# The final normalisation moved under the last two expert blocks

**Profiler page.** How to read it: one execution, slowest core, us unless ns; L and a number is a source line. 1 busy time by engine, 2 the same in 40 slices (tenths; PEclk the granted TensorE clock), 3 DMA queues, 4 the chain that set the end, 5 groups by cost and what they waited for, 6 DMA issues and landing times.

```text
span 1573.1 us, 32663 instructions
## 1 busy us (share of the span) xinstructions
PE 1479.4 (94%) x13888; PEld 936.6 (60%) x13888; DVE 528.6 (34%) x1113; ACT 394.1 (25%) x577; POOL 183.1 (12%) x244
## 2 busy tenths in 40 slices
PE   7999999999999999999993899999999999999980
PEld 3444445555554554455452777777777777777750
DVE  3860036535445554454458211111111111111114
ACT  4121035455445544222441100000000000000004
POOL 2011000110010011011101111111111111111110
PEclk9999999999999999999996999999999999999995
DMA  6132142133113234435582959999999999999958
GB/s 235 41 107 87 60 139 77 67 116 108 68 60 130 71 132 143 167 123 200 191 312 107 359 177 331 357 370 365 369 367 371 365 366 371 368 362 360 361 195 334
DMA packets 74688, 349.44 MB, mean 222 GB/s; under 512 B 9320, under 2 KB 22120, under 8 KB 62176
## 3 DMA queue, kind: packets, MB, share of 16 engines
q1 hardware_dynamic: 56624, 288.31, 48.9%
q0 software_dynamic: 17392, 58.18, 12.4%
q10 hardware_dynamic: 576, 1.59, 0.3%
HBM read 285.30 MB, written 62.75 MB: 221 GB/s over the span
## 4 chain that ended last, share of the span: by engine, by line
PE 51%; DVE 3%; DMA 3%; ACT 2%; issue 1%; DVEq 0%; SPq 0%; POOLq 0%; ACTq 0%
PE bank L2013 23%; PE bank L2031 13%; PE bank L1830 7%; PE bank L1899 2%; DMA wup<-w 2%; PE bank L1986 2%; PE bank L1917 1%; PE bank L1911 1%; ACT junk L1093 1%; PE bank L2046 0%; PE bank L1773 0%; DMA x_dram<-mid,sidx 0%; DVE wide L1378 0%; DVE early L1573 0%; PE bank L1782 0%
## 5 line engine op out<-in xcount | busy, mean ns | idle before, releaser
L1681 PE MATMUL bank<-wide,mid 128*128 128x512 f32 x960 | 422.1, 594 | 0.9 <-issue 0.9
L2013 PEld LDWEIGHTS bank<-xgT,wup 128*64 128x64 f32 (+1 forms) x7680 | 384.4, 141 | 28.1 <-issue 20.7
L2013 PE MATMUL bank<-xgT,wup 128*64 128x96 f32 (+4 forms) x7680 | 391.5, 255 | 4.1 <-ACT xgT L1058 1.9
L1681 PEld LDWEIGHTS bank<-wide,mid 128*128 128x128 f32 x960 | 179.4, 190 | 213.3 <-issue 212.6
L2031 PE MATMUL bank<-wide,hidT 128*128 128x512 f32 x512 | 225.6, 593 | 1.7 <-DVE mid L1614 1.7
L2031 PEld LDWEIGHTS bank<-wide,hidT 128*128 128x128 f32 x512 | 94.8, 190 | 109.6 <-issue 107.1
L1605 DVE TENSOR_TENSOR hidT<-sil,bank 128x512 f32<-128x512 f32 x30 | 20.6, 687 | 336.7 <-PE bank L2013 267.3
L1830 PE MATMUL bank<-early,mid 128*128 128x512 f32 x288 | 126.9, 595 | 2.2 <-issue 2.2
L1614 DVE TENSOR_SCALAR mid<-bank,gate_of 128x512 f32<-128x512 f32 x64 | 48.1, 751 | 192.1 <-PE bank L2031 192.1
L1076 ACT ACTIVATE sil<-bank 128x512 f32<-128x512 f32 x30 | 17.9, 597 | 373.8 <-PE bank L2013 373.8
L820 POOL DMA_INDIRECT x_dram<-mid,sidx x32 | 48.6, 1518 | 525.2 <-DVE gidx L1591 474.1
(11 more groups left out here) (256 smaller groups left out, 1259.7 us busy)
## 6 DMA issues: line engine op xcount, KB each, us to landing
wup<-w SPq DMA_DIRECT2D x64, 2048.0 KB, 16.7
wide<-w SPq DMA_DIRECT2D x32, 2048.0 KB, 10.3
u_dram<-ustage POOLq DMA_DIRECT2D x60, 256.0 KB, 2.3
rin<-u_dram SPq DMA_DIRECT2D x60, 256.0 KB, 4.5
mid<-w_in SPq DMA_DIRECT2D x23, 512.0 KB, 3.8
wide<-x_t SPq DMA_DIRECT2D x12, 512.0 KB, 11.6
mix_dram<-mixst POOLq DMA_DIRECT2D x24, 256.0 KB, 2.6
mid<-x_all SPq DMA_DIRECT2D x12, 512.0 KB, 5.4
```

The costliest lines, as they stand in the source:

```text
L1681: last = pe.matmul(PROJ[u % 3][:, :], wsec[:, slot, k, :], nT[:, k, g * GT:(g + 1) * GT], start=(k == 0), stop=(k == KT - 1))
L2013: last = pe.matmul(target[c0:c0 + wide_tile, at:at + rows], weights[:, s, k, f * P + c0:f * P + c0 + wide_tile], xgT[:, k, 0:rows], start= ...
```

**Old kernel.**

| what | value |
|---|---|
| time, median of 3 runs | 1575.77 us (1575.55 to 1577.21) |
| the profiled execution's own time | 1574.74 us |
| its span | 1573.1 us |
| mean granted TensorE clock, share of full speed | 0.973 |
| PE busy | 1479.4 us (94%) |
| DVE busy | 528.6 us (34%) |
| ACT busy | 394.1 us (25%) |
| POOL busy | 183.1 us (12%) |
| HBM read, written | 285.30 MB, 62.75 MB |

**Reference program.**

```python
    x = x + hierarchical_moe(rmsnorm(x, norm_ffn), router_group_w, router_group_b,
                             router_expert_w, router_expert_b, w1, w3, w2)
...
    def expert_block(args):
        toks, e = args
        xb = x_pad[toks]
        h = jax.nn.silu(xb @ w1[e]) * (xb @ w3[e])
        return h @ w2[e]
...
    y = jax.ops.segment_sum(y_sorted * gate_sorted[:, None].astype(x.dtype), tok_sorted, num_segments=T)
...
    return rmsnorm(x, norm_final)
```

**Change tried.** The last two blocks leave the run-time loop and come behind any overflow blocks, as blocks `used - 2` and `used - 1`; `used` is made even. The final loads wait for the additions of all blocks but these two, and for the up projections that still read the weights' space. All 12 tiles are then normalised and stored without what these two blocks add. The two blocks' rows are gathered again from `x1_dram`, get the blocks' outputs added in SBUF (a token that occurs in both gets both sums in the second, by a product with a 0/1 matrix of equal tokens, and the first block's copy of it is sent to spare rows behind the output), are normalised, and rewrite their rows of the output by two indirect stores, once all tiles are stored. The norm's gain is read from SBUF rather than from PSUM. In the routing, the 0/1 masks `hot` are divided over GpSimd, ScalarE and VectorE (9, 9 and 6 of 24; before 12 on GpSimd and 12 on VectorE), and five small operations place the two late blocks. Some semaphores are merged.

```diff
@@ -63,6 +63,7 @@
 FEWER = 8
 SOONER, LATER = slice(0, NT - 4), slice(NT - 4, NT)
 MAIN_BLOCKS = NE
+FIXED = MAIN_BLOCKS - 2
 SIX = 6
 LEAST, LESS = CAPACITY[-1][1] + 1, CAPACITY[-2][1] + 1
 LATE = min(NE, 2 * T // LEAST) - CAPACITY[-1][0]
@@ -77,10 +78,21 @@
 
 def capacity(b):
 
-    if not isinstance(b, int) or b >= MAIN_BLOCKS:
-        return P
+    return planned(b) if isinstance(b, int) and b < FIXED else P
+
+
+def planned(b):
+
     r = b if b < BIG_BLOCKS else (NE - b // 2 if b % 2 else b // 2 + 1)
     return [rows for first, rows in CAPACITY if first <= r][-1]
+
+HOT_BY = ("pool", "act", "pool", "dve", "act", "pool", "act", "dve")
+
+
+def hot_by(c, engine):
+
+    return HOT_BY[c % len(HOT_BY)] == engine
+
 
 C_MIX, C_SCALE, C_GAIN, C_LB = 0, KT, KT + POOLS, KT + POOLS + 1
 C_N = C_LB + 4 * HEADS
...
@@ -482,22 +518,30 @@
             if first % 2:
                 body(first, first % 2, capacity(first), capacity(first + 1))
                 first += 1
-            ends = [b for b in range(first + 2, MAIN_BLOCKS - 2, 2)
+            ends = [b for b in range(first + 2, FIXED - 2, 2)
                     if (capacity(b), capacity(b + 1)) != (capacity(b - 2), capacity(b - 1))]
-            ends += [MAIN_BLOCKS - 2, MAIN_BLOCKS]
+            ends += [FIXED - 2, FIXED]
             for start, end in zip([first] + ends[:-1], ends):
                 rows = [capacity(start), capacity(start + 1)]
                 with eng.Fori(0, (end - start) // 2) as i:
                     for j in range(2):
                         body(2 * i + (start + j), (start + j) % 2, rows[j],
-                             P if j and end == MAIN_BLOCKS else rows[1 - j])
-            rest = MAIN_BLOCKS
+                             P if j and end == FIXED else rows[1 - j])
             with eng.Fori(0, MAX_OVER // SIX) as k:
-                with eng.If(k * SIX + rest < used):
+                with eng.If(k * SIX + MAIN_BLOCKS < used):
                     with eng.Fori(0, SIX // 2) as i:
-                        for j in range(2):
-                            with eng.If(k * SIX + 2 * i + (rest + j) < used):
-                                body(k * SIX + 2 * i + (rest + j), (rest + j) % 2)
+                        with eng.If(k * SIX + 2 * i + MAIN_BLOCKS < used):
+                            for j in range(2):
+                                body(k * SIX + 2 * i + (FIXED + j), j)
+
+        FIRST_BEHIND = NT // 3 * 2 - 1
+        SECOND_BEHIND = FIRST_BEHIND + 2
+        SUMMED_AT = FIRST_BEHIND
+        ROOT_ORDER = list(range(NT))
+        ROOT_ORDER.insert(FIRST_BEHIND + 1, NT)
+        ROOT_ORDER.insert(SECOND_BEHIND + 2, NT + 1)
+        LAST_ROWS = planned(FIXED)
+        assert planned(FIXED + 1) == LAST_ROWS < P
 
         block = always.enter_context(nc.Block())
 
...
@@ -652,19 +696,23 @@
             load_expert(1, 1)
             load_expert(2, 0)
             blocks_loop(sp, 3, used, load_expert)
+            load_expert(used - 2, 0)
+            load_expert(used - 1, 1)
 
 
             for s in range(2):
-                sp.wait_ge(y_added[s], 16 * ((used + (1 - s)) >> 1))
+                sp.wait_ge(y_added[s], 8 * used - 16)
             sp.wait_ge(ymore_added, 16 * BIG_BLOCKS)
             for i in range(NT // 2):
+                sp.wait_ge(h3_ready, used - (1 if i < NT // 3 else 0))
                 sp.dma_start(final[:, 2 * i:2 * i + 2, :], x1_dram[2 * i * P:(2 * i + 2) * P, :].rearrange(
-                    "(t p) d -> p t d", p=P)).then_inc(final_loaded[i], 16)
+                    "(t p) d -> p t d", p=P)).then_inc(final_loaded[i if i < 2 else i // 2 + 1], 16)
             with sp.Fori(0, NT) as t:
-                sp.wait_ge(out_ready, 2 * t + 2)
+                sp.wait_ge(out_ready, t + 1)
                 sp.dma_start(out[ds(t * P, P), :], final[:, ds(t, 1), :].rearrange("p o d -> p (o d)")
                              ).then_inc(out_stored, 16)
             sp.wait_ge(out_stored, 16 * NT)
+            sp.wait_ge(last_stored, 16 * 2)
 
 
         @block.gpsimd
...
@@ -788,13 +836,14 @@
             pool.wait_ge(before_filled, 2)
             pool.memset(first_tile[:, :, 0:1], 0.0)
             pool.affine_select(out=before[:, :], in_=before[:, :], compare_op=ALU.is_ge, fill=0.0,
-                               base=0, pattern=[[-1, P]], channel_multiplier=1).then_inc(ranks_ready, 1)
+                               base=0, pattern=[[-1, P]], channel_multiplier=1).then_inc(before_filled, 1)
 
 
             pool.wait_ge(parts_ready, 1)
-            for c in range(0, 2 * NT, 2):
-                pool.tensor_scalar(hot[:, c, :], lane[:, :], parts[:, 1, c:c + 1], None,
-                                   ALU.is_equal).then_inc(hotrow_ready, 1)
+            for c in range(2 * NT):
+                if hot_by(c, "pool"):
+                    pool.tensor_scalar(hot[:, c, :], lane[:, :], parts[:, 1, c:c + 1], None,
+                                       ALU.is_equal).then_inc(hotrow_ready, 1)
 
 
             pool.wait_ge(routed, 1)
@@ -859,19 +908,48 @@
                 gather_rows(b + 2, s)
                 add_outputs(b - 1, 1 - s)
 
-            for b in range(3, MAIN_BLOCKS):
+            for b in range(3, FIXED):
                 rows_in_and_out(b, b % 2)
             with pool.Fori(0, MAX_OVER // SIX) as k:
                 with pool.If(k * SIX + MAIN_BLOCKS < used):
                     with pool.Fori(0, SIX // 2) as i:
-                        for j in range(2):
-                            with pool.If(k * SIX + 2 * i + (MAIN_BLOCKS + j) < used):
-                                rows_in_and_out(k * SIX + 2 * i + (MAIN_BLOCKS + j), j)
+                        with pool.If(k * SIX + 2 * i + MAIN_BLOCKS < used):
+                            for j in range(2):
+                                rows_in_and_out(k * SIX + 2 * i + (FIXED + j), j)
+            add_outputs(used - 3, 1)
+
+
             for s in range(2):
-                with pool.If(((used + (1 - s)) & 1) < 1):
-                    add_outputs(used - 1, s)
+                pool.wait_ge(xg_loaded[s], 8 * used)
+                pool.wait_ge(y_added[s], 8 * used - 16)
+            pool.wait_ge(xgT_ready, 2 * used)
             for s in range(2):
-                pool.wait_ge(xg_loaded[s], 16 * ((used + (3 - s)) >> 1))
+                pool.sem_inc(pool_turn, 1)
+                pool.indirect_dma_start(out=xg[0:LAST_ROWS, s, :], out_offset=None, in_=x1_dram[:, :],
+                                        in_offset=bass.IndirectOffsetOnAxis(ap=gidx[0:LAST_ROWS, s:s + 1], axis=0)
+                                        ).then_inc(last_loaded, 16)
+            pool.wait_ge(last_loaded, 32)
+            for half in range(2):
+                cs = slice(half * 512, (half + 1) * 512)
+                pool.wait_ge(y_copied, 2 * used - 3 + half)
+                pool.tensor_tensor(xg[0:LAST_ROWS, 0, cs], xg[0:LAST_ROWS, 0, cs], yst[0:LAST_ROWS, 0, cs],
+                                   ALU.add).then_inc(last_summed, 1)
+            pool.wait_ge(first_rstd_ready, 1)
+            pool.tensor_scalar(xg[0:LAST_ROWS, 0, :], xg[0:LAST_ROWS, 0, :], fss[0:LAST_ROWS, 2, NT:NT + 1], None,
+                               ALU.mult).then_inc(first_scaled, 1)
+            pool.wait_ge(first_scaled, 1)
+            pool.tensor_tensor(xg[0:LAST_ROWS, 0, :], xg[0:LAST_ROWS, 0, :], rowc[0:LAST_ROWS, R_FINAL:R_FINAL + D],
+                               ALU.mult).then_inc(first_scaled, 1)
+            pool.wait_ge(first_scaled, 2)
+            pool.wait_ge(first_rows_known, 1)
+            pool.wait_ge(out_stored, 16 * NT)
+            for s in range(2):
+                if s:
+                    pool.wait_ge(last_ready, 1)
+                pool.sem_inc(pool_turn, 1)
+                pool.indirect_dma_start(out=out[:, :],
+                                        out_offset=bass.IndirectOffsetOnAxis(ap=sidx[0:LAST_ROWS, s:s + 1], axis=0),
+                                        in_=xg[0:LAST_ROWS, s, :], in_offset=None).then_inc(last_stored, 16)
 
 
         @block.scalar
...
@@ -1049,6 +1127,13 @@
             act.wait_ge(gexp_ready, 4)
             act.activation(top[:, 1, :], top[:, 1, :], ACT.Exp).then_inc(gexp_done, 1)
 
+            act.wait_ge(parts_ready, 1)
+            for c in range(2 * NT):
+                if hot_by(c, "act"):
+                    chain.link(act.activation(hot[:, c, :], lane[:, :], ACT.Abs, scale=-1.0, bias=parts[:, 1, c:c + 1]))
+                    act.activation(hot[:, c, :], hot[:, c, :], ACT.Relu, scale=-1.0, bias=ones[:, 0:1]
+                                   ).then_inc(hotact_ready, 1)
+
             act.wait_ge(routed, 1)
             used = act.value_load(blocks_over[0:1, 0:1], min_val=0, max_val=MAX_OVER) + MAIN_BLOCKS
 
@@ -1066,7 +1151,7 @@
                 act.activation(xgT[:, :, P:ROWS], both[:, :, 0:MORE], ACT.Copy)
                 act.activation(xkept[:, :, :], both[:, :, MORE:MORE_ROWS], ACT.Copy).then_inc(xmoreT_copied, 1)
 
```

(203 more changed lines are left out.)

**After the run.** The kernel needs nearly the same time, 0.28% less.

| | before | changed |
|---|---|---|
| median of 7 runs, us | 1576.4 | 1572.05 (1569.48 to 1573.26) |
| ratio to before, 95% interval | 1 | 0.9972 (0.9961 to 0.9983) |
| the profiled execution's own time, us | 1574.74 | 1572.67 |
| its span, us | 1573.1 | 1571.0 |
| mean granted clock | 0.973 | 0.972 |

The change is faster by 4.4 us (2.7 to 6.1 by the interval), where 16 were forecast.

The account below looks back on a forecast made before the run. Expert computation was taken as bound by PE, with the gain at the end: 26 us of lead, less 7.5 for VectorE, plus 1.5, less 4 for the serial tail, gives 16 us gained; 1559.5 us predicted, range 1551 to 1567.

Parts of the forecast that it names:

- Expert computation ahead of the final pass: Up to the final loads: expert computation is bound by PE and stays nearly as it is.
- slower case: Near 1580 us if early-pass transfers delay last weights and each other, and the overflow loop stalls PE, together over 20 us; chance 0.04.
- A lead of 26 us for the final loads: Final pass moves forward about 26 us: loads need only block 29's addition (6.3 us to land); last down weights hold the queue until about 1513.2.
- Extra work on VectorE, 7.5 us less 1.5: Between the twelve tiles: copy, seven small operations and four combining passes cost 7.5 us; reading SBUF instead of PSUM returns perhaps 1.5.
- A serial piece of 10 us behind the last tile's store: At the end: store lands, two indirect stores of 1.6 us each, second lands; about 10 us instead of 5.8.
- GpSimd's sums and scalings fit beside VectorE: In the final pass: GpSimd's two sums and two scalings, about 9 us together, fit beside VectorE's work.
- At the router, masks moved and small operations added cancel: At the router: six masks fewer and five small operations more on VectorE cancel roughly.

**Why the prediction was wrong.**

The change moved the final normalisation under the last two expert blocks. The forecast was 1559.5 us, 16 us faster; it came out at 1572.05 against 1576.4 us. The sign was right and the size was off by a factor of almost four. The main cause is in two places that the forecast took as free or cheap: the skipped loop over overflow blocks, which the change puts in front of the last two blocks, cost 6 us, and GpSimd, which the change makes the last engine to finish, took 15 us from the last whole tile's store to the end instead of 10. With the loop taken out the kernel took 1565.87 us; with GpSimd's part after its sums taken out as well (two scalings and the two stores of rows that stand behind the tiles, so that these rows lack what the last two blocks add) it took 1554.04 us, a ratio to before of 0.9857 (0.9837 to 0.9877).

- **Expert computation ahead of the final pass was to stay nearly as it is.** This step failed. The run-time loop over overflow blocks is empty for these inputs, but each engine steps through its five passes. Before, it stood behind the last block, and on PE it ran under a down projection. Now it stands between blocks 29 and 30. PE's first branch in it takes 6.9 us, which the down projection in flight just covers; the four passes behind it are bare. PE stood idle for 3.92 us and then did the next 256 matmuls in 14.45 us instead of 11.63, since it came back at a granted clock near a half, the lower level of 1.2 GHz. Together that is 6.7 us. The first branch had taken 3.8 us before the change; at that length the gap would have been about 0.8 us, an estimate from 3.92 less the 3.1 us of difference. With the loop removed on PE alone, gap and slow matmuls were gone and the kernel took 1565.33 us; with it removed on SyncE alone, which issues the weights, it took 1571.07 and the gap stayed. So it was PE's sequencer, and not late weights. The forecast named a stall at this loop only as part of its slower case and gave it no term in the sum.
- **A lead of 26 us for the final loads.** It was 18.0 us; without the loop 24.5. The remaining 1.5 us were a misread row. The forecast gave the addition of block 29's rows 6.3 us to land, the median of three additions, and so took the load of the last down weights (w2) as the wait that ends last. In the profile before, that addition by itself landed 10.4 us after its issue, near 1514.8, and the final loads had gone out at 1539.30, 24.5 us later. In the changed kernel with the loop gone it took 10.2 us, and the loads went out as it landed.
- **Extra work on VectorE, 7.5 us less 1.5.** The size came out, from the loads to the last tile's store 34.2 us instead of 28.0, but in part by another path, and to that extent by luck. The final loads landed 14.9 us after their issue (median) instead of 10.5; beside them ran the gathers of the last two blocks' rows and the first tile stores. ScalarE waited 4.91 us for the fifth tile, and VectorE, done at 1539.3 with its copy of block 30's output and its small operations on the row list, idled for 1.31 us more. So VectorE came to the fifth tile 18.9 us after the loads were issued instead of 14.4, and what ended last there was a transfer; the copy and the small operations, 3.6 us, lay mostly under that wait. From there to the last tile's store it took 15.2 us instead of 13.6: the four passes that combine block 31's rows added 2.8 us, and a tile took 1.40 us instead of 1.62.
- **A serial piece of 10 us behind the last tile's store.** This term was mis-sized: 15.1 us. The chain of store, two indirect stores and landing was about what was forecast: issue at 1555.9, landed and seen at 1566.5, 10.6 us. That was luck in part, for in the rows of the kernel before these pieces add up to 13.7 us (5.8 from the last store to the end, 1.6 for one indirect transfer, 6.3 for the landing of the next); in the changed kernel the last tile was seen stored 3.4 us after its issue, and the row stores landed after 4.5. What was missing is GpSimd's drain at the end of its program: it started at 1560.7 and ended at 1570.8, 8.2 us after the second row store had left GpSimd and 4.3 us after the landing was seen. Without the two row stores the drain still took 8.0 us and the end came 11.8 us after the last tile's store. With GpSimd's program ended behind its sums the drain began at 1537.6 us, lay for 9.9 us under other work, and the end came after 4.2 us. Before the change GpSimd's drain of 10.2 us was over at 1543.4, some 30 us ahead of the end, so no wait of that profile showed it.
- **GpSimd's sums and scalings fit beside VectorE.** Right: they took 9.2 us together (2.5, 3.9 and 2.8), against 9 reckoned, and ended at 1557.5, ahead of the last tile's landing at 1559.2. They slow VectorE a little (below).
- **At the router, masks moved and small operations added cancel.** Right, within a microsecond: from the last store of normalised rows ahead of the router to block 29's w2 load it took 633.8 us (830.6 to 1464.4), before the change 634.4 (829.7 to 1464.1).
- **The slower case, transfers holding each other up.** It did not come about as a whole, but two of its parts did: the stall at the loop, at 6 us, and slower final loads, 14.9 us instead of 10.5. The lead was not eaten by transfers: with the loop gone, 5.8 of the 6.5 us that the loads gained arrived at the end.

What stays open is why PE's first branch of the loop takes 6.9 us. In that stretch one packet of 0.02 MB moved on the instruction queue in each kernel; before, where the other queues were nearly idle, the same branch took 3.8 us, and in the other traces with the loop in its new place on PE 6.6 to 7.2. That would fit a fetch of instructions behind a busy memory, but no run here isolates it. The Trainium skill (Advanced Engine Details and Errata, ISA Cache) gives instruction cache lines of 16 KB, which would fit the packet's size. The Trainium skill (Advanced Engine Details and Errata, Control Flow Timing) gives about 108 ns for a compare-and-branch; here the ordinary ones of this loop's `If` took 221 ns on PE and 50 ns on SyncE and ScalarE, so the measurement decides, and a whole skipped pass on PE took 0.8 us.

**What to carry to other kernels.**

Moving work across a run-time loop moves the loop too: an empty loop whose branches ran under matmuls can stand bare in its new place, and then costs its passes and the clock on top. Look at the sequencer's own rows of the line (branches, register operations), for the waits between engines do not show it. And before the last step of a program is given to another engine, read how long that engine's closing drain takes: here GpSimd's, 8 us behind its last work, was free as long as GpSimd ended early, and stood at the end of the program otherwise.

**What the runs showed of the hardware.**

- GpSimd's drain at the end of the program took 8.0 to 10.2 us in every kernel looked at. Counted from the end of GpSimd's last operation, or from the drain's own start where that came later, it took 8.0 to 8.2 us in the changed kernel and its variants and 8.9 before, also where no store of GpSimd was in flight; ScalarE's took 0.32 us.
- After 3.9 us of idleness PE's granted clock was 0.50 over the next 3 us and 0.54 over the first 6, and full after that. With the row stores left out the gap was 3.66 us and the clock was 0.50 over the next 3 us and full from there, so the same 256 matmuls took 13.09 us and not 14.45. By the Trainium skill (TensorE: Matmul & The Clock Gate, What's actually happening) there are just two levels, 1.2 and 2.4 GHz; the 0.50 of the stretch from 1488 to 1491 us agrees.
- VectorE's scaling of a tile took 1.28 us, but 1.87 and 3.17 for two that met GpSimd's scalings of rows (1550.68 to 1557.5); without these scalings, all took 1.28 or 1.29. The Trainium skill (SBUF — State Buffer, SBUF: two separate sides) has a VectorE operation with two SBUF inputs and a GpSimd operation that reads SBUF share a pair of ports, which the one that starts first holds to its end. The trace agrees only in part: the 3.17 us scaling ended 1.1 us after GpSimd's last scaling had, but the 1.87 us one ended at 1553.9, with GpSimd's operation running on to 1554.6, and two others that overlapped GpSimd's kept to 1.28 and 1.29.
